# A transformer stack on one core: residual add moved into the head of the next stage, three units multiplied per new tile, the norm taken at eviction

**Profiler page.** How to read it: one execution, slowest core, us unless ns; L and a number is a source line. 1 busy time by engine, 2 the same in 40 slices (tenths; PEclk the granted TensorE clock), 3 DMA queues, 4 the chain that set the end, 5 groups by cost and what they waited for, 6 DMA issues and landing times. The chain is left out here.

```text
span 2501.1 us, 35631 instructions
## 1 busy us (share of the span) xinstructions
PE 2304.6 (92%) x14396; PEld 1576.1 (63%) x14396; DVE 1117.8 (45%) x2014; ACT 995.1 (40%) x1787; POOL 20.8 (1%) x20
## 2 busy tenths in 40 slices
PE   6999998899999899999879999997989988999898
PEld 4664444588888576554337888875766546877455
DVE  3633345555542364244455555225267544313344
ACT  4413333444442342323344444224266554324453
POOL 0000001000000000000100000000000000000000
PEclk8999999899999999999989999998999879999699
DMA  4111110122222111111102222222211012222000
GB/s 181 35 36 51 51 48 22 51 101 89 97 101 68 70 68 36 52 52 37 49 17 101 85 101 85 101 85 75 98 54 52 18 34 84 70 97 70 1 1 34
DMA packets 23782, 159.84 MB, mean 64 GB/s; under 512 B 2880, under 2 KB 3520, under 8 KB 4800
## 3 DMA queue, kind: packets, MB, share of 16 engines
q1 hardware_dynamic: 23616, 157.53, 18.1%
HBM read 155.43 MB, written 2.10 MB: 63 GB/s over the span
## 5 line engine op out<-in xcount | busy, mean ns | idle before, releaser
L652 DVE TENSOR_TENSOR arena_r<-ring,arena_r 128x512 fp32r<-128x512 f32 x424 | 290.3, 691 | 559.7 <-ACT arena_r L643 559.4
L643 ACT ACTIVATE arena_r<-ring 128x512 fp32r<-128x512 f32 x424 | 264.6, 631 | 613.7 <-PE banks L698 570.2
L696 PE MATMUL banks<-oT_r,arena_r 128*128 128x512 f32 x1008 | 408.1, 405 | 26.4 <-DVE hT_r L683 16.9
L698 PE MATMUL banks<-oT_r,arena_r 128*128 128x512 f32 x1008 | 402.0, 399 | 0.0
L697 PE MATMUL banks<-hT_r,arena_r 128*128 128x512 f32 x928 | 370.8, 400 | 0.0
L722 PE MATMUL banks<-hT,ring 128*128 128x512 f32 (+1 forms) x576 | 281.1, 618 | 20.9 <-DVE hT L863 20.9
L696 PE MATMUL banks<-arena_r,arena_r 128*128 128x512 f32 x592 | 243.2, 411 | 22.9 <-DVE arena_r L683 11.3
L696 PEld LDWEIGHTS banks<-oT_r,arena_r 128*128 128x128 f32 x1008 | 191.2, 190 | 80.1 <-DVE hT_r L683 36.4
L697 PE MATMUL banks<-arena_r,arena_r 128*128 128x512 f32 x608 | 238.9, 393 | 0.0
L698 PE MATMUL banks<-arena_r,arena_r 128*128 128x512 f32 x592 | 233.2, 394 | 0.0
L698 PEld LDWEIGHTS banks<-oT_r,arena_r 128*128 128x128 f32 x1008 | 191.4, 190 | 46.9
(11 more groups left out here) (373 smaller groups left out, 2995.0 us busy)
## 6 DMA issues: line engine op xcount, KB each, us to landing
ring<-weights SPq DMA_DIRECT2D x142, 1024.0 KB, 4.9
xT<-x_features SPq DMA_DIRECT2D x2, 1024.0 KB, 6.4
arena<-memory SPq DMA_DIRECT2D x2, 1024.0 KB, 4.9
y_features<-xT SPq DMA_DIRECT2D x8, 256.0 KB, 2.0
const<-constants SPq DMA_DIRECT2D x1, 1088.0 KB, 8.6
const<-constants SPq DMA_DIRECT2D x1, 512.0 KB, 9.1
arena<-positions SPq DMA_DIRECT2D x1, 256.0 KB, 5.1
small<-late_vectors SPq DMA_DIRECT2D x1, 151.5 KB, 5.3
```

Of the source, the lines that this page charges most:

```text
L643: act.activation(hi, self.stream.block(b, n), ACT.Copy).then_inc(self.chip.sem("hi_ready"), 1)
L652: vec.tensor_tensor(lo[:, 0:n * P], self.stream.block(b, n), hi[:, 0:n * P].bitcast(F32), ALU.subtract).then_inc(self.chip.sem("lo_ready"), 1)
L696: pe.matmul(out, w_hi, hi, start=k == 0, stop=False)
L698: ins = pe.matmul(out, w_lo, hi, start=False, stop=k == nk - 1)
```

**Starting point.**

- time, median of 3: 2501.71 us (2500.85 to 2502.88)
- profiled execution: 2503.24 us, span 2501.1 us
- TensorE matmul busy: 2304.6 us, 92%
- TensorE weight load busy: 1576.1 us, 63%
- VectorE busy: 1117.8 us, 45%
- ScalarE busy: 995.1 us, 40%
- GpSimd busy: 20.8 us, 1%
- mean granted TensorE clock: 0.956 of full speed

**Reference program.**

```python
for l in range(DEPTH):                       # DEPTH = 2
    h = rms_norm(x, pre_mix_g[l])
    z = h @ w_in[l]
    ...
    mix = jnp.concatenate([o_a, o_b, o_c, o_d], axis=-1) @ w_out[l]
    x = x + rms_norm(mix, post_mix_g[l])
    h = rms_norm(x, pre_ffn_g[l])
    gate = causal_dwconv(h @ w_gate, conv_w)
    y = (jax.nn.gelu(gate, approximate=True) * (h @ w_up)) @ w_down
    x = x + rms_norm(y, post_ffn_g[l])
# layer 3 (differential)
proj = rms_norm_2(x, a_norm) @ a_w_in        # q, k, v, qm, gate
y = jnp.concatenate([o, om], axis=-1) * jax.nn.silu(gate)
x = x + y @ a_w_out
# layer 4 (stick-breaking)
kv = rms_norm_2(x, kv_norm) @ w_kv_shared
proj = rms_norm_2(x, b_norm) @ b_w_in        # q, qm, gate
x = x + jnp.concatenate([o, om], axis=-1) * jax.nn.silu(gate) @ b_w_out
```

**Modification.** The residual add moves into the head of the next stage. There a new class, `Arrival`, takes the x tiles one by one: VectorE scales the old result and adds it to x, ScalarE takes the high part of x times the gain, VectorE the low part, and TensorE multiplies each new tile with three units, whose three banks stay open. The squares of x are summed beside that, and 1/rms multiplies the products when VectorE takes them out of PSUM (in the token-major value products ScalarE or VectorE does, by a column). The two layers of the loop are unrolled, and their small vectors are loaded once at the start. In the input stage the unit "misc" becomes a split product, and GpSimd makes the normalised x that the later stages read. In the differential layer the memory units come first, the gate steps are spread evenly, and the gates use tanh (0.5 in a later factor) in place of sigmoid.

```diff
+def keep_warm(chip, pe, n):
+
+    for _ in range(n):
+        pe.matmul(chip.psum[NORM_BANK], chip.c("ones"), chip.c("cosm"), start=True, stop=True)
...
+GROUP = 3
+
+
+class Arrival:
+
+
+    def __init__(self, chip, split, u0, gain, hi, lo, r, sq=None, added=None):
+        self.chip, self.split, self.units = chip, split, [split.stream.plan.units[u] for u in range(u0, u0 + GROUP)]
+        self.gain, self.hi, self.lo, self.r, self.sq, self.added = gain, hi, lo, r, sq, added
+        self.last = u0 + GROUP - 1
+
+    def tensor(self, pe):
+        chip = self.chip
+        if self.added:
+            keep_warm(chip, pe, 2)
+        banks = [chip.dense.fill(pe) for _ in self.units]
+        for k in range(KD):
+            if self.sq:
+                norm_sum(chip, pe, k, self.sq)
+            pe.wait_ge(chip.sem("x_lo"), k + 1)
+            for bank, (_, b0, nk) in zip(banks, self.units):
+                split_passes(chip, pe, self.split, bank, b0, k, nk, (self.hi(k), self.lo(k)))
+
+    def scalar(self, act, a):
+        chip, split, sq = self.chip, self.split, self.sq
+        split.scalar_chunks(act, GROUP)
+        for k in range(KD):
+            if self.added:
+                act.wait_ge(chip.sem("res_ready"), k + 1)
+            act.activation(self.hi(k), chip.x(k), ACT.Copy, scale=self.gain(k)).then_inc(chip.sem("x_hi"), 1)
+            if k == KD // 2:
+                split.scalar_chunks(act, 2 * GROUP)
+            if sq:
+                if k >= len(sq):
+                    act.wait_ge(chip.sem("sums_ready"), k - len(sq) + 1)
+                act.activation(sq[k % len(sq)], chip.x(k), ACT.Square).then_inc(chip.sem("sq_ready"), 1)
+        split.scalar_chunks(act, GROUP + len(split.tiles))
+        if sq:
+            norm_rstd(chip, act, a, 0, self.r)
+        split.scalar(act, self.last)
+
+    def vector(self, vec, v):
+        chip, split = self.chip, self.split
+        scaled, summed = Chain(v), Chain(v)
+        for k in range(KD + 2):
+            last = scaled.last
+            if self.added:
+                src, gain, r = self.added
+                if k < KD:
+                    scaled(vec.scalar_tensor_tensor(src(k), src(k), gain(k), r, ALU.mult, ALU.mult))
+                if 1 <= k <= KD:
+                    vec.wait_ge(*last)
+                    summed(vec.tensor_tensor(chip.x(k - 1), chip.x(k - 1), src(k - 1), ALU.add), chip.sem("res_ready"))
+            if k < GROUP:
+                split.vector_chunks(vec, k + 1)
+            if k >= 2:
+                i = k - 2
+                vec.wait_ge(chip.sem("x_hi"), i + 1)
+                vec.scalar_tensor_tensor(self.lo(i), chip.x(i), self.gain(i), self.hi(i).bitcast(F32),
+                                         ALU.mult, ALU.subtract).then_inc(chip.sem("x_lo"), 1)
+                if i == KD // 2:
+                    split.vector_chunks(vec, 2 * GROUP)
+        split.vector_chunks(vec, GROUP + len(split.tiles))
+        if self.sq:
+            vec.wait_ge(chip.sem("rstd_ready"), 1)
+        split.vector(vec, self.last)
...
-def input_stage(chip, stream, l, small_dram):
+def input_stage(chip, stream, l, added):
 
     nc = chip.nc
-    chip.start()
+    chip.start(dense=7)
     u0, u1 = stream.units("misc", "dz1")
     r = chip.t(X_RSTD)
-    evac = [[(ACT.Copy, 1.0, chip.t(MISC)[0:96, :], slice(0, 96))]]
-    evac += [[(ACT.Copy, 1.0, chip.t(DR + i), ALL)] for i in range(6)]
-    evac += [[(ACT.Copy, 1.0, chip.t(DZ + i), ALL), (ACT.Sigmoid, 1.0, chip.t(DZS + i), ALL)] for i in range(2)]
-
+    dst = [chip.t(MISC)[0:96, :]] + [chip.t(DR + i) for i in range(6)] + [chip.t(DZ + i) for i in range(2)]
     raw, cv, sq = ([chip.t(b + i) for i in range(n)] for b, n in ((DR, 6), (DC, 6), (DSQ, 4)))
     hi, lo = chip.o_r, lambda k: chip.t_r(DZS + 2 + k)
-    split = Split(chip, stream, u0 + 1, u1, pairs_of(chip.t_r, DZS + 2 + KD, 4), before=1)
+    split = Split(chip, stream, u0, u1, pairs_of(chip.t_r, DZS + 2 + KD, 4), group=GROUP)
+    arrival = Arrival(chip, split, u0, lambda k: chip.s("pre_mix", k), hi, lo, r, sq if added else None, added)
...
+        @block.gpsimd
+        def _(pool):
+            if added:
+                pool.wait_ge(chip.sem("rstd_ready"), 1)
+                pool.wait_ge(chip.sem("res_ready"), KD)
+            for k in range(KD):
+                pool.tensor_tensor(chip.h(k), chip.x(k), r, ALU.mult).then_inc(chip.sem("pool_step"), 1)
+                pool.wait_ge(chip.sem("pool_step"), 2 * k + 1)
+                pool.tensor_scalar(chip.h(k), chip.h(k), chip.s("pre_mix", k), None, ALU.mult).then_inc(chip.sem("pool_step"), 1)
...
-            product(chip, pe, stream, u0, chip.h, m=96, each=lambda k: pe.wait_ge(chip.sem("h_ready"), k + 1))
-            for u in range(u0 + 1, u1):
-                split_product(chip, pe, split, u, lambda k: (hi(k), lo(k)),
-                              each=(lambda k: pe.wait_ge(chip.sem("x_lo"), k + 1)) if u == u0 + 1 else None)
+            arrival.tensor(pe)
+            for u in range(u0 + GROUP, u1):
+                split_product(chip, pe, split, u, lambda k: (hi(k), lo(k)))
...
-            for k in range(KD - 2, 2 * KD):
+            for k in range(KD - 2, KD):
...
-            for k in range(KD):
-                act.wait_ge(chip.sem("res_ready"), k + 1)
-                norm_square(chip, act, KD + k, chip.x(k), sq)
-            norm_rstd(chip, act, a, 1, chip.t(X_RSTD))
...
-            residual(chip, vec, v, chip.h, lambda k: chip.s("post_mix", k), r, None, chip.sem("res_ready"))
...
+            arrival.tensor(pe)
+            for u in range(u0 + GROUP, down):
+                split_product(chip, pe, split, u, lambda k: (chip.o_r(k), chip.h_r(k)))
...
-                    vec.wait_ge(chip.sem("gate_ready"), j + 1)
+                    v(vec.tensor_tensor(g, chip.dense.full(vec, 2 * j), xr, ALU.mult), chip.sem("dense_used"))
                     v(vec.tensor_scalar(c, g, w(2), None, ALU.mult))
                     v(stt(c[:, 1:], g[:, :S - 1], w(1), c[:, 1:], ALU.mult, ALU.add))
                     v(stt(c[:, 2:], g[:, :S - 2], w(0), c[:, 2:], ALU.mult, ALU.add), chip.sem("conv2_ready"))
                     split.vector(vec, u0 + 2 * j + 1)
+                    v(vec.tensor_tensor(up[j % 2], chip.dense.full(vec, 2 * j + 1), xr, ALU.mult), chip.sem("dense_used"))
...
-    return units + memory_units(chip, lambda i: chip.t(OUT_DIFF[6 + i]))
+    units[0].needs = (("q_ready", 12), ("dense_used", 6))
+    return memory_units(chip, lambda i: chip.t(OUT_DIFF[6 + i])) + units
 
 
 class Pace:
 
 
-    def __init__(self, steps, **does):
-        self.steps, self.does = steps, does
+    def __init__(self, steps, over, **does):
+        self.steps, self.over, self.does = steps, over, does
 
     def made(self, i):
-        return min(self.steps, AHEAD + 2 * (i + 1))
+        return min(self.steps, AHEAD + (self.steps - AHEAD) * (i + 1) // self.over)
 
...
                 split.scalar_chunks(act, ready_chunks(steps))
                 for g in range(gates.done, steps // KD):
-                    dense_evac(chip, act, [(ACT.Copy, 1.0, chip.t(LG8 + g), ALL)])
                     gates.done = g + 1
-                    if g % HALF == HALF - 1:
-                        act.wait_ge(chip.sem("dense_used"), 6 + g + 1)
-                        for j in range(g - HALF + 1, g + 1):
-                            if j >= 2:
-                                act.wait_ge(chip.sem("gate_ready"), j - 1)
-                            a(act.activation(sig[j % 2], chip.t(LG8 + j), ACT.Sigmoid), chip.sem("sig_ready"))
-                        act.preload_act_table_set(EXP_LN)
+                    act.wait_ge(chip.sem("dense_used"), 6 + g + 1)
+                    if g:
+                        act.wait_ge(chip.sem("gate_ready"), g)
+                    a(act.activation(sig, chip.t(LG8 + g), ACT.Tanh, scale=0.5), chip.sem("sig_ready"))
...
-            def square(k):
-
-                act.wait_ge(chip.sem("res_ready"), k + 1)
-                if k >= 2:
-                    act.wait_ge(chip.sem("sums_ready"), k - 1)
-                act.activation(xsq[k % 2], chip.x(k), ACT.Square).then_inc(chip.sem("gate_ready"), 1)
...
-        with nc.Fori(0, DEPTH) as l:
-            w1 = lambda i: a_w[bass.ds(l * plan.slots + i, 1), :, :].rearrange("a p n -> p (a n)")
-            stream = Stream(chip, plan, w1)
-            input_stage(chip, stream, l, small[bass.ds(l, 1), :, :].rearrange("a p n -> p (a n)"))
+        setup_stage(chip, Stream(chip, plan, lambda i: a_w[i, :, :]), a_const, a_x, a_lb, a_small1)
+        added = None
+        for l in range(DEPTH):
+            stream = Stream(chip, plan, lambda i, l=l: a_w[l * plan.slots + i, :, :])
...
-            out_stage(chip, stream)
-            glu_stage(chip, stream)
-        late_layer(chip, "diff", 0, a_small2, a_pos, a_mem, a_w, DEPTH * plan.slots)
```

(106 more changed lines are left out.)

221 lines of the change are left out of this document (95 added, 126 removed).

**Estimate beforehand.** TensorE, busy 92% of the span, was taken to bound the kernel. From 2502 us, 66 for the seams and 15 for the differential attention's tail came off and 3 for the input stage came back: 2424 us, range 2385 to 2460.

**After the run.** Run time went down by 1.7%.

The changed kernel took 2459.91 us, the median of four runs (2458.08 to 2463.08), where the kernel before took 2502.3 us beside it. The ratio is 0.9832, with a 95% interval from 0.982 to 0.9845: 42 us less, where 78 us less were forecast, and a hair under the upper end of the range. At 1.7% the saving is under the 2% from which a change is called faster here: it counts as "same", to which the forecast gave a chance of 0.02, against 0.95 for "faster".

What follows compares the result with a forecast made beforehand.

Steps and rivals of the forecast that it cites:

- the one that the forecast named: Seams between stages: second norm, the loop's turn and the small load leave TensorE's path, the residual stays; 66 us saved.
- the estimate of a head: Seam after the old stage's norm: VectorE needs 21 us, in which TensorE can do 72 matmuls, not 24 or fewer.
- the term for the input stage: Input stage, evictions moved to VectorE: it may turn VectorE-bound and return some 3 us.
- The seam from the feed-forward to the second input stage: Seam at the second input stage: 15 us saved.
- the estimate of the seams: Savings: 11 us at each feed-forward seam, 15 second input stage, 18 first late layer, 6 last layer, 5 first input stage.
- The first input stage: Start of the first input stage: 5 us saved.
- The seam into the last layer: Seam at the last layer, which has no residual in it: 6 us saved.
- The tail of the differential attention: Evenly spread gate steps and memory units first should raise the clock, 0.50 over 20 us: another 15 us saved.
- The way to a slower kernel: VectorE's ordered queue holds back weight splits in all six stages, some 15 us each: 2510 us; chance of slower 0.03.
- the room that was claimed: Moving evictions to VectorE fits, as VectorE is 55% busy where TensorE is full.
- the forecast's own measure: First feed-forward seam: from last output-stage product to the first 24 matmuls done, worth 5.6 us; one seam costs about 23 us.

Runs made afterwards that it cites:

- both costs out: The changed kernel with sums of squares cut to 16 columns for tiles 1 to 7 and GpSimd's 16 second-layer input-stage instructions left out: 2424.5 us.

**Why the prediction was right on the direction and wrong on the size.**

The main cause of the measured 42 us is the one that the forecast named, at half its size: in the four seams where a residual is added, the way from the last product of one stage to the end of the sixth unit of the next fell from 249.5 to 222.5 us in sum. The first product of the next stage no longer waits until all of x is added, squared, summed and turned into 1/rms: in the four seams together it starts 54 us earlier than before (in the first feed-forward 10.4 us after the last product, in place of 22.1), but half of that is lost again behind it.

With the sums of squares put ahead of all products, so that no product runs beside the residual, the kernel took 2467.5 us, where the changed kernel took 2459.9 and the kernel before 2502.3. In three of the four seams the first product then started as late as before, and the seams took 238.8 us. So 16.3 of the 27 us hang on products beside the residual, net of what the sums cost inside the stream. The other 10.7 us are not shown to be the norm's alone. Of these, 7.9 us lie in the seam into the differential layer, where VectorE in the kernel before stood idle until that layer's small vectors had landed, a load that the change issues one stage earlier:

```profile
1705.22 1.42 DVE L2317 SCALAR_TENSOR_TENSOR hT<-xT,small,arena 128x512 f32<-128x512 f32 x2 [10.71 <-DMA small<-late_vectors]
```

In each feed-forward seam it is 3 us. In the first of them the first products ran at a granted clock of 0.50 before (468.3 to 475.9 us) and at 1.00 with the sums ahead (473 to 478 us), which fits but is not tried alone. The change also puts two matmuls without use ahead of each of these heads to keep TensorE busy; leaving them out was not tried.

The step that failed is the estimate of a head: VectorE as the pace, 21 us, "in those TensorE can do 72 matmuls". The 72 products of the first feed-forward head took 26 us. The estimate left out the eight sums of the squares of x. Before the change they ran in a stretch in which TensorE only waited for the residual, and cost little; now each stands between the products of two tiles. A tile took 2.95 us, nine products of 0.23 us and a sum of 0.86 us, with no idle time of TensorE from tile to tile but for one wait of 1.3 us, and VectorE busy for 13.6 of 26 us. With the sums of seven tiles in eight cut to 16 columns a tile took 2.31 us and the kernel 2430.9 us, 29 us less, of which 23.5 lie in the five stages with such a head; the four seams fell from 222.5 to 203.0 us. The sums are plain fp32: a sum of 128x512 took 0.86 us, 3.7 times the 0.23 us of a rounded product of the same size. On this the Trainium skill, "FP8 and Floating Point Precision", section "TensorE Precision Notes", says that true fp32 takes four passes through the array; the ratio in this trace agrees with it, nearly. A rounded sum was not run.

The second step that failed is the term for the input stage, some 3 us returned because VectorE might become the bound. It was sized from VectorE's own work, and GpSimd was not looked at. The diff gives GpSimd 16 instructions there, which run beside VectorE's convolution: three of the convolution's instructions took 3.54 us in sum beside them and 2.32 us without, a low part of the weights up to 1.79 us for some 0.69, and TensorE waited 5.6 us for low parts. With those GpSimd instructions left out the stage took 67.7 us in place of 75.8, and the kernel 2451.4 us. So the seam from the feed-forward to the second input stage, for which 15 us were forecast, gave nothing in all: from the last product ahead of it to the last product of the input stage it took 77.1 us, before and after. The Trainium skill, "GPSIMD Engine Reference", section "1. Specifications", says that GpSimd shares its SBUF interfaces with VectorE and that VectorE instructions with two SBUF inputs contend with it. The trace agrees in kind: the instructions that slowed read two tiles in SBUF, though not each of that kind slowed; the one that evicts from PSUM stayed at 0.68 us, and the one with a single tile as input at 0.48 us.

Apart from these two the estimate of the seams holds. With both costs out, the four seams fell by 52.2 us (249.5 to 197.3), where 55 us had been forecast for them (11, 15, 11 and 18), and the kernel took 2424.5 us. Seam by seam it was 11.2, 13.7, 9.4 and 17.8 us. That the whole time then equals the forecast of 2424 us is partly chance: other terms were off in both directions.

- The first input stage, with 5 us forecast, gave nothing: it went from 59.2 to 61.4 us. GpSimd has its 16 instructions there too, and VectorE's low parts of x took 1.18 us there (the median), against 0.75 in the second layer's head, where GpSimd is idle; but what cost the stage its time was not tried alone.
- The seam into the last layer, with 6 us forecast, gave more together with the stage ahead of it. The output stage fell by 8.1 us, as the sums left it, and the projection stage by 4.2 us, although the sums came into its head: further on in that stage TensorE had waited 7.2 us for ScalarE to evict the value products, and in the changed kernel, where six PSUM banks take turns in place of two and VectorE evicts part of the products, it doesn't wait there. The forecast had no term for this, and it was not tried alone.
- The tail of the differential attention did get its clock back: the last eighth of that stage was granted 0.57 before and 0.93 after, and the stage gave 11.9 us of the 15 forecast. But the reason given, the even spread of the gate steps and the memory units placed first, isn't shown. With the old pace put back alone the stage took 193.2 us, with the memory units put last alone 190.3 us, against 195.2 us in the changed kernel and 207.1 before. Neither is needed as long as the other stands; both put back together was not tried.

Two other differences of that stage can be read from the traces and were not tried alone either. TensorE's wait for the first square fell from 9.7 to 3.7 us, as ScalarE now makes it ahead of the weight splits. And ScalarE loads a table of functions twice, not five times, at 1.28 us each. Before, the sigmoids of the gates came in two batches, each between two table loads, and TensorE waited 3.9 us behind the first batch and 5.1 us behind the second. The second, in the kernel before:

```profile
1983.58 1.28 ACT L2649 ACT_TABLE_LOAD   x1
1984.87 1.29 ACT L2649 ACTIVATE arena<-arena 128x512 f32<-128x512 f32 x2
1986.32 1.36 ACT L2649 ACTIVATE arena<-arena 128x512 f32<-128x512 f32 x2 [0.15 <-DVE arena L2681]
1987.70 1.28 ACT L2650 ACT_TABLE_LOAD   x1
1989.98 0.66 PE L1733 MATMUL banks<-const,arena 128*128 128x128 f32 x2 [5.09 <-ACT arena L1777]
```

From 1990 to 2010 us the granted clock was then 0.50. In the changed kernel, whose gates use tanh, TensorE's longest wait in that stage behind the one for the first square is 2.0 us, and with the old pace or with the memory units last it is no longer than that. So the traces point to the batches of sigmoids; as no run brought them back, the cause of those 11.9 us stays open.

The way to a slower kernel, VectorE holding back the weight splits in all six stages, came true in one stage alone, and there because of GpSimd. Behind the head of the feed-forward VectorE had the room that was claimed: TensorE ran there without a gap, with VectorE busy for 40 of 61 us.

Three readings under the forecast were off, and none of them decides the outcome. The last product ahead of the first feed-forward ended at 446.3 us, not about 448. The 24th split product ended at 478.8 us, not near 476, so that seam cost 27 us by the forecast's own measure, not 23. And the wait of 13.1 us ahead of a plain product, which the forecast counted to the seams with a residual, belongs to the first input stage, which has none; in the second one it was 7.8 us.

**What to carry to other kernels.**

When work is moved beside a stream of matmuls, count what TensorE itself does there: a reduction by matmul that was free in a wait costs its full time inside the stream, and in plain fp32 that was as much as almost four rounded products. When work goes to an engine that was idle, look at which busy engine runs at that moment, and read the duration of that one's instructions before and after, not only the idle one's. A change made of several parts should be sized part by part: two of the parts here, the even pace of the gate steps and the memory units placed first, could be taken back, one at a time, at no cost.

**What the runs showed that was not expected.**

VectorE's instruction with a scalar and two tiles as input, 128x511 in fp32, took up to 1.66 us beside GpSimd and 0.75 us without, more than double. In that stage the instructions of VectorE with two tiles in SBUF that took 1.65 to 1.79 us all began while GpSimd multiplied two tiles (1.3 to 1.6 us); of the fifteen that began while it multiplied a tile by a column, five took 1.06 to 1.09 us and ten were not slowed. Taking the order of the memory units back made the kernel faster, 2451.8 us against 2459.9, of which 4.9 us lie in the differential stage, so one part of the change works against it. Stages with the same instructions differ between profiles by up to 4 us with where half clock is granted: the first delta stage took 122.6 us in the changed kernel, with a clock of 0.94 in the slice from 61.4 to 122.8 us, and 118.9 us in the kernel with the old pace of the gate steps.
